# The entries of two expert mixtures in a two-layer trunk: picks multiplied between token tiles, diagonals last, and a first expert named by tile 0

## The chip, the cores and the metric

The kernel runs on one core of one Trainium2 chip. The core has five engines that run side by side and meet at semaphores: TensorE (PE in the profile, its weight loads PEld), VectorE (DVE), ScalarE (ACT), GpSimd (POOL) and SyncE (SP, which only issues transfers here). The metric is the device time of one execution in microseconds, the median over runs.

## The reference

The input is 256 tokens of width 1024, with 16 learned tokens put in front: 272 tokens. Two layers follow. The first is a convolution module (product with a gate, depthwise convolution of width 31, norm, product), then a mixture of experts. The second is differential attention, with keys and values made from the stream after layer one, then another mixture. After every sub-layer the stream is normed: x <- LayerNorm(ALPHA * x + sublayer(x)). The mixture is what matters here:

```
g_prob = softmax(x2d @ w_group + b_group)          # 4 groups
g_w, g_idx = top_k(g_prob, 1)                      # one group for each token
e_logits = (x2d @ w_expert + b_expert) of that group   # 4 experts in it
e_w, e_idx = top_k(softmax(e_logits), 2); e_w = e_w / sum(e_w)
combine = sum over both picks of one_hot(4 * g_idx + e_idx) * (g_w * e_w)
for each of the 16 experts:  out += combine[:, e] * ((silu(x2d @ w1) * (x2d @ w3)) @ w2)
```

w1 and w3 are 1024 x 512 and w2 is 512 x 1024, all float32, so an expert has 6 MB of weights.

## The kernel before

**Items.** A mixture doesn't compute every expert for every token. Each token has two picks. VectorE counts the picks of each expert, gives every pick a place, and the places of an expert are cut into items of 32 (`SLOTS`). The experts are put in an order of turns: by their counts (`key` = 16 * count + 15 - e, so no ties), the largest first, then in turn the smallest left and the largest left. In the first layer experts 0, 1 and 2 have the first three turns whatever their counts (`FIXED`), so that their weights can be loaded long before; in the second layer no turn is fixed.

**An item on TensorE** (`item`): w1 and w3 against the gathered tokens (L754), the gather of the next item's tokens by a product with its 0/1 pick matrix (`gather`, L726), two transposes of the hidden rows (L762), the transposes of the gathered tokens (`turn_gathered`, L737), and w2 (L775). ScalarE makes the silu (L1186, with a load of its function table in front of it) and moves the gathered rows; VectorE multiplies by the w3 half (L1655), copies the transposed tokens (`move_gathered`, L1644) and makes the next pick matrix (`pick_item`, L1633 to L1638). ScalarE stores the item's result to `ybuf` in DRAM.

**Weights.** SyncE loads them in halves of bricks into a ring of 9 bricks (three experts), at most four transfers in flight. An expert's w1 and w3 wait until the expert three turns earlier has done its last hidden product, and w2 until its last item. In the second layer the first expert's transfers wait for the end of the attention projection (`r_made`) and for the name of the expert with most picks (`biggest_ready`, L419); the second expert's wait for the tables.

**The entry of a mixture.** In the first layer the logits come for all three token tiles at once (128, 128 and 16 tokens). TensorE transposes the stream back to rows tile by tile (L698), four transposes to a bank, and ScalarE copies them to `tok`. VectorE ranks the logits (`post_and_route`, L1476 to L1490) and makes the 0/1 picks `Asum`. TensorE's `route` multiplies them: with ones to totals by tile (L707), and with a triangle to ranks inside the experts (L709, L711). VectorE then makes counts and keys (L1515 to L1521), in the second layer the name of the largest expert (L1525, L1526), the order of turns, the places, the first pick matrix (L1633 to L1638), the tables of items for the loops of all engines (`tab_ready` L1592, `order_ready` L1596), the weights of the picks (L1601 to L1607), the places in `ybuf` (L1621), and the pick matrix of the last item (`late_pick`, L1618). On TensorE `mixture` waits for all rows in `tok`, adds half of tile 0's residual into PSUM (`tokens`, L590), runs products that no one reads (`keep_warm`, L570; the profile shows each as two instructions), gathers and transposes the first item, and loads the table's counts.

In the second layer the row tiles come one after the other out of the attention projection (`project_rows`, L975): tile 0's logits are there while tile 1's rows are still being made. VectorE's order there is written out by hand at the end of its program (`row_stats`, `normalise`, `row_logits`), then `post_and_route(1)`.

**The closing.** The last item's rows aren't stored but multiplied straight from ScalarE's and VectorE's copies with the turned `late_pick` (`turn_late_pick` L782, `move_late_pick`, `late_rows` L597). GpSimd gathers all other rows by index from `ybuf`; TensorE adds a part of them through diagonal matrices of the pick weights (`wdiag`, and `stacked` for the 16 tokens of tile 2; L1176, L1180; `weighted_rows` L603), VectorE the rest (L1683). A norm follows.

## Time and profile before

| | |
|---|---|
| median of 3 runs | 762.78 us (762.73 to 762.9) |
| the profiled execution, its own time | 760.1 us |
| span of the profiled execution, first to last instruction | 758.3 us |
| TensorE's mean granted clock, share of full | 0.965 |
| busy: PE, PEld, DVE, ACT, POOL | 688.0, 420.8, 302.8, 210.5, 18.2 us |
| first mixture, first item to last y product | 177.9 to 380.7 us |
| second mixture, the same | 585.3 to 738.8 us |
| weight transfers of both mixtures | 120 of 1 MB |

Busy times say little about the end, since the engines overlap. The timelines and the chain of waits do: in brackets behind a row stands how long the engine was idle before the instruction, and what released it. A group of instructions in a row (x20) is given with the start of the first and the time to the end of the last.

### The profile page before, as it was taken

The numbers are of one execution on the slowest core, as the hardware profiler recorded it, in microseconds if no ns is written. First come the engines' busy times: TensorE is split into PE (matmuls) and PEld (weight loads), VectorE is DVE, ScalarE is ACT, GpSimd is POOL, SyncE is SP. The second block draws the span as 40 slices with busy tenths as digits, with TensorE's granted clock in tenths as the row PEclk, the third lists the DMA queues.
The fourth block names the chain that finished last, engine by engine and source line by source line (L and its number), as shares of the span: only waits on it lengthen the run. The fifth ranks groups of instructions, "written<-read, shape, count | busy, mean of one in ns | idle before, by whom it ended". The sixth has DMA issues, their size and how long they took to land.

```text
span 758.3 us, 18765 instructions
## 1 busy us (share of the span) xinstructions
PE 688.0 (91%) x7547; PEld 420.8 (55%) x7548; DVE 302.8 (40%) x915; ACT 210.5 (28%) x546; POOL 18.2 (2%) x22
## 2 busy tenths in 40 slices
PE   6999789978999989988699999999987999999995
PEld 5887458744545455544237747856553555554551
DVE  0899751265222222221054402767147212222226
ACT  1641341252222212221032101477321222222211
POOL 0000000020000000000200000000000000000001
PEclk9999799989999999999699999999998999999998
DMA  9999331503699799999899800000107986925944
GB/s 290 360 390 378 103 140 61 217 0 117 243 383 394 276 389 375 343 365 360 318 345 387 325 0 0 2 1 2 56 0 277 399 345 221 405 107 198 406 167 164
DMA packets 87246, 176.42 MB, mean 233 GB/s; under 512 B 7824, under 2 KB 21881, under 8 KB 87209
## 3 DMA queue, kind: packets, MB, share of 16 engines
q1 hardware_dynamic: 73200, 158.41, 56.5%
q0 software_dynamic: 2528, 9.57, 3.5%
q10 hardware_dynamic: 11481, 7.94, 3.4%
q8 instruction: 24, 0.39, 0.2%
q14 instruction: 13, 0.11, 0.0%
HBM read 164.11 MB, written 11.80 MB: 232 GB/s over the span
## 4 chain that ended last, share of the span: by engine, by line
PE 65%; DMA 17%; DVE 7%; ACT 4%; issue 3%; ACTq 2%; POOL 1%; SPq 0%; DVEq 0%; POOLq 0%
PE ps L754 14%; DMA ring<-in_moe_w 14%; PE ps L775 8%; PE ps L544 7%; PE ps L668 4%; PE ps L908 4%; PE ps L884 4%; PE ps L975 3%; PE ps L726 2%; PE ps L640 2%; PE ps L651 2%; PE ps L737 2%; PE ps L822 2%; PE ps L943 1%; DVE work L1655 1%
## 5 line engine op out<-in xcount | busy, mean ns | idle before, releaser
L754 PE MATMUL ps<-ring,work 128*32 128x256 f32 x2816 | 165.1, 387 | 20.0 <-DMA ring<-in_moe_w 10.3
L754 PEld LDWEIGHTS ps<-ring,work 128*32 128x32 f32 x2816 | 96.4, 111 | 82.4 <-issue 32.8
L1066 ACT ACTIVATE work<-ps 128x256 f32<-128x256 f32 (+6 forms) x148 | 53.2, 373 | 234.2 <-PE ps L775 100.7
L1655 DVE TENSOR_TENSOR work<-work,ps 64x256 f32<-64x256 f32 x44 | 18.7, 425 | 202.8 <-ACT work L1186 183.3
L775 PE MATMUL ps<-ring,work 128*32 128x256 f32 x1408 | 90.0, 384 | 0.0
L726 PE MATMUL ps<-tok,work 128*32 128x256 f32 (+1 forms) x928 | 65.6, 390 | 0.0
L1403 DVE SCALAR_TENSOR_TENSOR work<-work,wdw 128x272 f32<-128x272 f32 x150 | 65.1, 493 | 1.0
L544 PE MATMUL ps<-xT,ring 128*128 128x272 f32 x256 | 59.3, 393 | 1.5 <-DMA ring<-in_conv_w_pw 1.4
L775 PEld LDWEIGHTS ps<-ring,work 128*32 128x32 f32 x1408 | 38.8, 109 | 35.9 <-DVE work L1657 13.1
L544 PEld LDWEIGHTS ps<-xT,ring 128*128 128x128 f32 x256 | 48.4, 190 | 11.8 <-issue 1.5
L1186 ACT ACTIVATE work<-ps 64x256 f32<-64x256 f32 x42 | 15.8, 375 | 88.9 <-PE ps L754 88.9
L726 PEld LDWEIGHTS ps<-tok,work 128*32 128x32 f32 (+1 forms) x928 | 29.4, 111 | 18.8 <-issue 3.3
L1644 DVE COPY work<-ps 128x256 f32<-128x256 f32 x46 | 19.5, 425 | 43.6 <-PE ps L737 43.2
L1186 ACT ACT_TABLE_LOAD x21 | 26.9, 1283 | 20.2 <-issue 20.1
L668 PE MATMUL ps<-xT,ring 128*128 128x272 f32 x128 | 31.1, 407 | 0.3 <-DVE xT L1735 0.3
L975 PE MATMUL ps<-ring,work 128*128 128x512 f32 x64 | 29.9, 605 | 0.0
L908 PE MATMUL ps<-xT,ring 128*128 128x256 f32 x128 | 29.1, 383 | 0.0
L668 PEld LDWEIGHTS ps<-xT,ring 128*128 128x128 f32 x128 | 25.3, 198 | 5.8 <-DVE xT L1735 0.4
L884 PE MATMUL ps<-ring,xT 128*128 128x512 f32 x64 | 27.6, 592 | 0.0
L908 PEld LDWEIGHTS ps<-xT,ring 128*128 128x128 f32 x128 | 23.9, 190 | 4.2 <-issue 0.5
L762 PEld LDWEIGHTS ps<-const,work 64*128 64x128 f32 x88 | 8.8, 139 | 29.4 <-issue 29.4
L822 PE MATMUL ps<-work,tok 32*32 32x272 f32 x744 | 19.9, 461 | 5.1 <-issue 2.9
(267 smaller groups left out, 715.7 us busy)
## 6 DMA issues: line engine op xcount, KB each, us to landing
ring<-in_moe_w SPq DMA_DIRECT2D x120, 1024.0 KB, 12.1
ring<-in_conv_w_pw SPq DMA_DIRECT2D x12, 1024.0 KB, 11.9
ybuf<-work ACTq DMA_DIRECT2D x42, 128.0 KB
ybuf<-const POOLq DMA_DIRECT2D x2, 2560.0 KB, 11.2
ring<-in_kv_w_k SPq DMA_DIRECT2D x4, 1024.0 KB, 14.9
ring<-in_kv_w_v SPq DMA_DIRECT2D x4, 1024.0 KB, 11.2
ring<-in_attn_w_q SPq DMA_DIRECT2D x4, 1024.0 KB, 11.2
ring<-in_attn_w_o SPq DMA_DIRECT2D x4, 1024.0 KB, 10.8
```

The lines of the kernel that those rows point to most:

```text
L544: last = pe.matmul(ps[:, 2 * (c % 2) + s, 0:T0], w[:, k, s, (c % 2) * P:(c % 2 + 1) * P], xT[:, k, :], start=(k == 0), stop=(k == NC_ - 1))
L668: last = pe.matmul(ps[:, n % banks, 0:T], w[:, k, (c % 4) * P:(c % 4 + 1) * P], src[:, k, lo:lo + T], start=(k == 0), stop=(k == NC_ - 1))
L726: last = pe.matmul(ps[SLOTS * q:SLOTS * (q + 1), 2, 0:256], pick[0:rows, j, :], tok[0:rows, j, q * 256:(q + 1) * 256], start=(j == 0), sto ...
L754: last = pe.matmul(ps[SLOTS * q:SLOTS * (q + 1), 0, 0:256], xTg[:, k, :], w[:, k, (q % 2) * 256:(q % 2 + 1) * 256], start=(k == 0), stop=( ...
L775: last = pe.matmul(ps[SLOTS * q:SLOTS * (q + 1), 1, 0:256], hT[:, k, :], w2[:, k, q * 256:(q + 1) * 256], start=(k == 0), stop=(k == 3), s ...
L822: last = pe.matmul(ps[ROWS * (k % 4):ROWS * (k % 4 + 1), CONV_BANKS[i][r], 0:T0], diag(i * TAPS + k)[rows, :], glu[rows, c, k:k + T0], sta ...
L884: last = pe.matmul(ps[:, 4 + i, :], xT[:, k, j * P:(j + 1) * P], w[:, k, :], start=(k == 0), stop=(k == NC_ - 1))
L908: last = pe.matmul(q_bank(c), w[:, k, (c % 4) * P:(c % 4 + 1) * P], xT[:, k, META:T0], start=(k == 0), stop=(k == NC_ - 1))
L975: last = pe.matmul(r_bank(i, half), oT[i][:, k, :], w[:, k, :], start=False, stop=(k == HEADS - 1), skip_group_check=True)
L1066: return act.activation(dst, src, ACT.Copy)
L1186: act.activation(hs[64:128, :], ps[0:64, 0, 0:256], ACT.Silu).then_inc(sem(f"silu_ready{l}"), 1)
L1403: ins = dve.scalar_tensor_tensor(cv[:, c, :], glu[:, c, k:k + T0], tap(k, c), cv[:, c, :], ALU.mult, ALU.add)
```

## The change

Five edits, which belong to the entries of both mixtures.

- `route` of the first layer: TensorE's products of the picks are issued after the transposes of tile 1, in front of those of tile 2.
- The fillers: the first layer's are cut from 6 to 2; the second layer has 4 in front of the wait for the rows and 1 behind the residual product, where it had 6.
- Ranking by tile: `rank` is cut out of `post_and_route`. The second layer ranks tile 0 as soon as its logits are there and tile 1 later. TensorE multiplies tile 0's picks alone with ones, right behind the attention projection, and VectorE (`guess_first`) names the expert with most picks of tile 0 as the first one to load. Its key is raised by 16 * 1024 later, so that it gets the first turn.
- `move_gathered` of the first item stands in front of the weights of the picks in the second layer too, and `turn_late_pick` behind the items in both.
- The diagonals are made by ScalarE after the items, behind the copy of the turned late pick, where it made them before the first item.

```diff
...
         work = sb("work", [P, 7104])
-        small = sb("small", [P, 804])
+        small = sb("small", [P, 820])
...
-        LATE_BANK = (4, 7)
+        LATE_BANK = (4, 4)
...
         big = sm(1)
+        first_of = sm(16)
+        TILE_PROD = 1100
...
-                if l == 0:
-                    turn_late_pick(l)
+                turn_late_pick(l)
                 tokens(1, 0)
...
                         last.then_inc(sem("tok_turned"), 1)
-                route(l)
+                    if j == 1:
+                        route(l)
...
                 n = TILES[l]
-                pe.wait_ge(sem("picks_ready"), l + 1)
+                pe.wait_ge(sem("picks_ready"), (1, 3)[l])
                 pe.matmul(ps[:, 6, 0:16 * n], cst("ones"), Asum[:, 0:n, :], start=True, stop=True).then_inc(sem("totals_ready"), 1)
...
                 pe.sem_inc(sem(f"y_ready{l}"), 1)
+                if l == 1:
+                    keep_warm(2, 4)
                 pe.wait_ge(sem("tok_ready"), 6 if l == 0 else 10)
                 tokens(0, 0)
-                keep_warm(2, 6)
+                keep_warm(2, 2 if l == 0 else 1)
                 gather(l, 0, True, range(TILES[l]))
...
                 tokens(0, 1)
-                if l == 1:
-                    turn_late_pick(l)
                 pe.wait_ge(sem("tab_ready"), l + 1)
...
             project_rows(1, 1, range(6, HEADS))
+            pe.wait_ge(sem("picks_ready"), 2)
+            pe.matmul(ps[:, 6, 0:16], cst("ones"), Asum[:, 0:1, :], start=True, stop=True).then_inc(sem("totals_ready"), 1)
             logits_of(1, 0)
...
-                if l == 1:
-                    move_late_pick()
-                act.wait_ge(sem("weights_ready"), l + 1)
...
-                                       scale=wts[0:rows, c, 2:3]).then_inc(sem("weights_turned"), 1)
+                def diagonals():
+                    act.wait_ge(sem("weights_ready"), l + 1)
+                    for j in range(2):
+                        for c in range(2):
+                            act.activation(wdiag[:, 2 * j + c, :], ident, ACT.Copy, scale=wts[:, c, j:j + 1]).then_inc(sem("weights_turned"), 1)
+                    if l == 0:
+                        rows = T0 - 2 * P
+                        for c in range(2):
+                            act.activation(stacked[32 + 32 * c:32 + 32 * c + rows, :], ident[0:rows, 0:rows], ACT.Copy,
+                                           scale=wts[0:rows, c, 2:3]).then_inc(sem("weights_turned"), 1)
...
                     move(y_late[:, q * 256:(q + 1) * 256], ps[SLOTS * q:SLOTS * (q + 1), 1, 0:256]).then_inc(sem("y_late_ready"), 1)
-                if l == 0:
-                    move_late_pick()
+                move_late_pick()
+                diagonals()
                 combine(l)
...
+            ranked = []
+            def rank(l, lo, hi):
+                n = hi - lo
+                G = lg[:, lo:hi, 0:4]
...
+                of_rank(Asum, 2.0, ALU.is_lt).then_inc(sem("picks_ready"), 1)
+                begin(of_rank(AA[:, 0], 0.0, ALU.is_equal))
+                ranked.append((made_gmax, begin(of_rank(AA[:, 1], 1.0, ALU.is_equal))))
+            def guess_first():
+                dve.wait_ge(sem("totals_ready"), 2)
+                step(dve.scalar_tensor_tensor(key, ps[:, 6, 0:16], float(EXPERTS), cst("last_minus_e"), ALU.mult, ALU.add))
+                step(dve.tensor_reduce(big, key, AX, ALU.max))
+                dve.tensor_copy(biggest_i[0:1, 0:1], big[0:1, 0:1]).then_inc(sem("biggest_ready"), 1)
+                step(dve.tensor_scalar(first_of, key, big, float(EXPERTS * 1024), ALU.is_equal, ALU.mult))
+                step(dve.tensor_tensor(first_of, first_of, cst("last_minus_e"), ALU.add))
             def post_and_route(l):
...
                     step(dve.tensor_copy(lg[:, 0:n, :], ps[:, 7, 64:64 + 20 * n].rearrange("p (n e) -> p n e", e=20)))
+                if l == 0:
+                    rank(l, 0, n)
+                made_gmax, made_AA = ranked[-1]
                 G = lg[:, 0:n, 0:4]
-                quads = lg[:, 0:n, :].rearrange("p n (a e) -> p (n a) e", e=4)
...
-                made_AA = begin(of_rank(AA[:, 1], 1.0, ALU.is_equal))
                 after(made_gmax)
...
                     step(dve.tensor_copy(turn_of[:, 0:fixed], turns[:, 0:fixed]))
-                dve.wait_ge(sem("totals_ready"), l + 1)
+                dve.wait_ge(sem("totals_ready"), (1, 3)[l])
                 step(dve.tensor_reduce(counts, ps[:, 6, 0:16 * n].rearrange("p (n e) -> p e n", e=16), AX, ALU.add))
...
-                made_key = begin(dve.scalar_tensor_tensor(key, counts, float(EXPERTS), cst("last_minus_e"), ALU.mult, ALU.add))
+                made_key = begin(dve.scalar_tensor_tensor(key, counts, float(EXPERTS), cst("last_minus_e") if fixed else first_of, ALU.mult, ALU.add))
                 made_live16 = begin(dve.tensor_scalar(live_, counts[:, fixed:], 0.0, None, ALU.is_gt))
...
                 if not fixed:
-                    step(dve.tensor_reduce(big, key, AX, ALU.max))
-                    dve.tensor_copy(biggest_i[0:1, 0:1], big[0:1, 0:1]).then_inc(sem("biggest_ready"), 1)
                     normalise(1, 1)
...
                 dve.tensor_copy(tab[0:1, l, ORDER:], table[0:1, ORDER:]).then_inc(sem("order_ready"), 1)
-                if l == 0:
-                    move_gathered(l, 0, True)
+                move_gathered(l, 0, True)
...
                 n = dve.value_load(tab[0:1, l, EXPERTS:EXPERTS + 1], min_val=MIN_ITEMS, max_val=MAX_ITEMS)
-                if l == 1:
-                    move_gathered(l, 0, True)
                 with dve.Fori(0, n) as g:
...
             row_logits(0)
+            rank(1, 0, 1)
+            guess_first()
             row_stats(1, 1)
...
             row_logits(1)
+            rank(1, 1, 2)
             post_and_route(1)
...
             combine(1)
```

## Rows read from the trace of the kernel before

**Rows 1.** The page's chain of waits: share of the span by engine.

```profile
PE 65%; DMA 17%; DVE 7%; ACT 4%; issue 3%; ACTq 2%; POOL 1%; SPq 0%; DVEq 0%; POOLq 0%
```

**Rows 2.** Chain of waits in order of time: start us, length us, what.

```profile
181.85 1.28 ACT L1186
...
259.23 3.50 PE ps L754 x64
...
263.49 8.22 DMA ring<-in_moe_w
...
359.32 12.47 DMA ring<-in_moe_w
```

**Rows 3.** Timeline, first mixture's entry: start, length, instruction, idle before and its releaser.

```profile
161.74 4.53 PE L698 MATMUL ps<-const,xT 128*128 128x128 f32 x20 [2.26 <-ACT xT L1138]
...
166.61 0.21 DVE L1515 TENSOR_REDUCE small<-ps 128x16 f32<-128x48 f32 x1 [2.84 <-PE ps L707]
...
167.94 5.31 PE L570 MATMUL ps<-const 128*128 128x512 f32 x12
...
171.83 0.26 DVE L1637 TENSOR_TENSOR work<-work 128x96 f32<-128x96 f32 x1
...
173.18 1.64 PE L726 MATMUL ps<-tok,work 128*32 128x256 f32 x24
...
177.94 3.66 PE L754 MATMUL ps<-ring,work 128*32 128x256 f32 x64 [1.26 <-issue]
...
179.89 1.28 ACT L1176 ACTIVATE work<-const,small 128x128 f32<-128x128 f32 x4 [4.56 <-DVE small L1622]
...
183.15 0.38 ACT L1186 ACTIVATE work<-ps 64x256 f32<-64x256 f32 x1
...
184.13 0.31 PE L762 MATMUL ps<-const,work 64*128 64x64 f32 x2 [1.52 <-DVE work L1655]
```

**Rows 4.** Timeline, second mixture's entry.

```profile
563.39 0.69 DVE L1828 BATCH_NORM_STATS2 small<-tok 128x6 f32<-128x512 f32 x1 [4.15 <-ACT tok L1066]
...
567.27 0.33 DVE L1476 TENSOR_TENSOR work<-small 128x160 f32<-128x160 f32 x1
...
569.46 0.64 PE L707 MATMUL ps<-small,const 128*128 128x32 f32 x2 [2.77 <-DVE small L1490]
...
570.33 0.59 PE L711 MATMUL ps<-small,const 128*128 128x16 f32 x2
...
572.31 43.35 SPq L353 DMA_DIRECT2D ring<-in_moe_w  x18
...
574.68 5.92 PE L570 MATMUL ps<-const 128*128 128x512 f32 x12
...
577.22 0.23 DVE L1637 TENSOR_TENSOR work<-work 128x64 f32<-128x64 f32 x1
...
580.03 0.16 DVE L1596 CAST tab<-small 1x17 int32<-1x17 f32 x1
...
585.33 3.66 PE L754 MATMUL ps<-ring,work 128*32 128x256 f32 x64 [1.30 <-DVE work L1644]
...
591.78 0.59 PEld L775 LDWEIGHTS ps<-ring,work 128*32 128x32 f32 x16 [0.40 <-DMA ring<-in_moe_w]
```

**Rows 5.** Windows of TensorE: us, busy (instructions), granted clock, DMA share, GB/s.

```profile
161.00:166.00 5.00, 4.26 (x20) 0.50 0.00 0
166.00:168.00 2.00, 2.00 (x13) 0.93 0.00 0
...
575.00:577.00 2.00, 2.00 (x4) 0.78 1.03 388
```

**Rows 6.** Timeline of the closings, first layer, then second.

```profile
382.00 0.48 ACT L1066 ACTIVATE work<-ps 32x384 f32<-32x384 f32 x1 [0.42 <-PE ps L782]
...
384.86 1.99 PE L603 MATMUL ps<-work 128*128 128x512 f32 x4
...
744.07 0.75 DVE L1683 SCALAR_TENSOR_TENSOR work<-work,small 128x512 f32<-128x512 f32 x1 [1.77 <-DMA work<-ybuf,pos_i]
```

54 lines of the change are left out of this document (23 added, 31 removed).

## The prediction

> **What bounds the kernel.** I read first the page's chain of waits: TensorE stands on 65% of it, DMA on 17%, VectorE on 7% [rows 1]. A delay in front of TensorE is therefore paid in full, unless a wait for weights follows that swallows it. The second view is the chain in order of time over the first mixture [rows 2]: from the entry to 263 us TensorE with small waits, then nine pieces of weight transfer from 263.49 us on, the last of them starting at 359.32. The reader should ask what started those transfers: the piece before them is TensorE's at 259.23, whose end freed bricks of the ring. So an earlier entry moves the transfers with it; they don't absorb it. The second mixture has almost no DMA on the chain. Third I read the timelines of both entries, from the last transposes to the second weight product [rows 3, 4], asking of each engine what it stood behind. What is seen there is queue order: fillers, transposes and diagonals ahead of work whose data are there.
>
> **First entry: route between tiles.** 20 transposes run from 161.74 us, 0.22 us each; VectorE, done with its picks, is idle for 2.84 us before it reads the totals at 166.61 [rows 3]. After 12 of the 20 the route can start at 161.74 + 12 x 0.22 = 164.4 us. The array runs there at the lower of its two levels, 1.2 GHz [rows 5], so I price the product as the second layer's at that level, 0.64 us [rows 4], and a hand-over of 0.1: totals read at 165.1, 1.5 us earlier (bounds 1.3 to 1.8, as the product takes 0.3 to 0.8). VectorE's chain to the first pick follows: 172.09 - 1.5 = 170.6.
> What is late now is tile 2: its eight transposes start after the whole route, 1.46 us in the second layer (569.46 to 570.92 [rows 4]), some more with three tiles, so at 166.1 instead of 164.4, and the tokens are complete about 1.4 us later. Behind them on TensorE stand the residual product, the fillers and the gather. The fillers fall from 12 instructions to 4: 8 x 0.44 = 3.5 us less (5.31 us for 12 [rows 3]). Net the gather starts 3.5 - 1.4 = 2.1 us earlier, at 171.1, with the pick there. From gather to first item it is 177.94 - 173.18 = 4.76 us, and nothing in that is touched: first item at 175.9, **2.0 us** earlier (bounds 1.3, if tile 2 costs 2.2, to 2.5, where the pick is the last to come).
>
> **First entry: diagonals last.** ScalarE makes six scaled identities from 179.89 us, when VectorE has the weights, and only then loads the table for the silu, 181.85 to 183.13 [rows 2, 3]. The first hidden product ended at 181.60, so the silu at 183.15 was 1.55 us late, and TensorE's next product waited until 184.13. Without them the table is loaded long before, and I take **1.5 us** (bounds 0.5, if the second pick, which keeps its place behind the weights, holds the second gather instead; and 1.55).
> Where they go: behind ScalarE's copy of the late picks, which ends at 382.48 [rows 6]. Six at 0.32 us (1.28 for four) end at 384.4; TensorE's first product with them begins at 384.86. So nothing, with 0.45 us of cover; the square root's table load behind them, 1.28 us, is done at 385.7, and its operand needs these products, which end at 386.85. In the second closing the row gather is what is waited for until 744.07, 1.77 us of VectorE's time [rows 6]; four diagonals and the four products that turn the late picks (no longer ahead of the first item) are worth less than 2 us in all on two engines side by side, so I put 0, at most 0.3. The late picks' other PSUM bank, the scratch at 1100 and 16 more columns cost no instruction.
>
> **Second entry: tile 0's picks.** VectorE was idle for 4.15 us up to 563.39 [rows 4]. Ranking both tiles took it from 567.27 to 569.46; one tile, the same steps on half the elements, is between half of that and all of it; I take 1.7 us, near all, since the steps are short and wait for each other. Put into the idle stretch, the picks come before TensorE has finished the projection whose copy is counted at 563.39, so its new wait is over when it gets there; behind it stand tile 1's logits and transposes, later by one product, 0.3 to 0.6 us. Then VectorE waits for that product and names the expert in five steps of about 0.2: tile 1's statistics, and roots, normalising and logits behind them, come **0.6 us late**. The second ranking gives back 0.5 and the naming that was in the way about 0.3: picks, tables and the pick for the gather come at about the old times, 577.45 for the pick, 580.19 for the order (-0.3 to +0.6).
> Six transfers now start before the table is made. First issue was 572.31, 2.85 us after the totals product began; that product moves to 562.6, so the issue comes at 564.7 to 565.5. The first expert's last half was used 19.5 us after the first issue, and the product waited 0.40 us for it [rows 4]; now it lands by 585. The second expert is still named by the tables, as the queue runs dry or a little before.
>
> **Second entry: TensorE's queue.** The gather stood behind twelve fillers, 574.68 to 580.60, although the pick was there at 577.45 [rows 4]. Now eight run from 571.1, in time in which TensorE waited for the tokens, and two behind the residual product. At 2.4 GHz throughout, the pick would limit the gather, 577.5; at 1.2 throughout it would start at 581.4, later than now. The mean level was 0.78 in 575 to 577 [rows 5]; with TensorE running from 571.1 on I take the middle: half of the eight at 0.86 us, half at 0.43, then four at 0.43: 576.3, then 578.1 for the gather. From there the first entry's 4.76 us hold, less 0.55 for 16 gather products in place of 24, since neither the turned late picks nor VectorE's weights stand before the first item's copy any more: first item at 582.3, not 585.33: **3.0 us** (bounds 0, at 1.2 GHz; 3.5). The table is there 2.1 us before that. Of the 0.40 us wait for weights I count **0.2**. The copy moved ahead of the weights puts the second pick behind both, 5.2 us after the copy as in the first entry, 0.2 later than the second gather wants it: **-0.2**.
>
> **Order.** The router worked out on the reference's inputs gives expert 9 the most picks, by tile 0 (103, next 93) and by all tokens (220, next 205): seven items of 32. The order of experts stays as it is, and seven items cover the second expert's transfers.
>
> **Sum.** 2.0 + 1.5 + 3.0 + 0.2 - 0.2 = 6.5 us. The profiled execution took 760.1 us (758.3 of span), so 753.6; the median of the runs lies 2.7 us above it, which I carry: 762.78 - 6.5 = **756.3 us**. All low bounds together (1.3, 0.5, 0, 0, -0.2, and 0.3 for the closings) leave 1.3 us: 761.5; all high ones (2.5, 1.55, 3.5, 0.4, 0) 7.95: 754.8.
>
> **Rivals.** (a) *The level doesn't rise in the first entry.* With fewer fillers the array could stay at 1.2 GHz: the residual product starts 1.0 us ahead of the fillers' 167.94, so now at 166.9 + 1.4 = 168.3; it and the fillers are six at 0.86 = 5.2 us, the gather comes at 173.5 and is 1 us longer, the first item at 179.3, 1.4 us late; the silu's 1.5 us make the entry worth nothing: 762.78 - 3.0 = 759.8 us. For it: through 161 to 166 us, with transposes alone, the level is 0.50. Against: it is 0.93 on the mean of 166 to 168, so it rose by 166.3, with transposes and one route product behind it [rows 5].
> The Trainium skill ("TensorE: Matmul & The Clock Gate", Part 4: PE-mode transpose) says that transposes don't count as activity the way other products do. By that rule (a) is likelier, 759.8 us against 756.3; the trace's rise speaks against it.
> (b) *The second entry gives nothing*, because its fillers run at 1.2 GHz: 762.78 - 3.5 = 759.3 us. For it: the level was still below full in 575 to 577. Against: TensorE now runs from 571.1, and two fillers fewer stand there.
> (c) *The closings cost.* If the first layer's six diagonals and the table load behind them get on the way, 1.9 + 1.3 = 3.2 us: 756.3 + 3.2 = 759.5. Against: the cover counted above.
> (d) *Slower: tile 0 names a minor expert.* One with a single item has some 7.3 us of products (585.33 to 591.78, and the last one's 0.9 [rows 4]), which end near 589.6. The next expert is named by the tables at 580.2; its transfers start a little later and its last half comes into use 19.5 us after that, near 600.5: TensorE waits up to 11 us, and 762.78 - 6.5 + 11 = 767.3 us. It decides from 6.5 us of waiting on; a first expert of two items or more stays below. Against: the counts above.
>
> **Chances.** Forecast 0.70 (own range 755.2 to 757.6), (a) 0.09, (b) 0.09, (c) 0.05, (d) 0.03, anything else that eats the gain 0.04. 755.0 to 759.5 holds the forecast, (b) and (c), a little over 8 in 10. Within 0.2%, 1.5 us, about what a measurement of this kernel can tell from no change: 0.05, from the last case and the edge of (a); slower 0.04, from (d) and the rest; faster 0.91.
>
> **What would show it.** First layer: totals read near 165.1 us; gather near 171.1; the silu just behind the first hidden product, no table load between; the long run of transfers from near 260, not shorter. Second layer, with 3.5 us off all its times: first transfer some 7 us closer to the projection, statistics of tile 1 0.6 us later, the gather 2.4 us and the first item 3.0 us closer to the projection's end, no wait for DMA in that item; closings of the same length. Wrong, if a gather stays where it is, if the level during an entry's fillers is 0.5 throughout, or if the transfers of 263 us don't move.

## The result, and the profile after

The changed kernel took 755.55 us (median of 6 runs, 753.47 to 756.85), the kernel before 762.75 us beside it: a ratio of 0.9898 (0.9865 to 0.9932), so about 1% faster, with an interval that lies below 1. That is 7.2 us between the medians and 7.8 by the ratio (5.2 to 10.3 by its interval), where 6.5 was forecast. The profiled execution took 755.76 us, of which 753.9 are span, 4.4 less than in the profile before. That difference of two single executions holds more than the change: GpSimd's first scaling product comes 2.43 us later, and the first mixture from its second item to its last product is 1.87 us shorter. So the kernels are compared by stretches.

Two stretches carry the comparison. *First entry*: from GpSimd's first scaling product of the first mixture (155.00 us before, 157.43 after) to the second item's first hidden product. *Second entry*: from TensorE's first transpose of tile 0's rows to the second item's first hidden product in the second mixture. The expectations below count the second entry from the last projection products (31.90 us before, 27.94 after); that gives nearly the same, 3.96 for 3.95, but that later mark moves in some kernels. The last column runs from the end of the last y product to the end of the issue of the last output transfer, 2.1 us before the span's end.

| us | first entry | second entry | last product to the end |
|---|---|---|---|
| before | 32.29 | 40.14 | 17.30 |
| after | 30.14 | 36.19 | 17.05 |

Timeline of the changed kernel, first mixture's entry; the rows answer to [rows 3]:

```profile
164.18 2.82 PE L699 MATMUL ps<-const,xT 128*128 128x128 f32 x12 [1.81 <-ACT xT L1141]
...
167.40 0.21 DVE L1536 TENSOR_REDUCE small<-ps 128x16 f32<-128x48 f32 x1 [1.19 <-PE ps L708]
...
167.97 1.03 PE L699 MATMUL ps<-const,xT 128*16 128x128 f32 x8
...
169.72 1.12 PE L592 MATMUL ps<-tok,const 128*128 128x512 f32 x2 [0.72 <-ACT tok L1069]
...
170.68 1.88 PE L572 MATMUL ps<-const 128*128 128x512 f32 x4
...
172.93 1.64 PE L727 MATMUL ps<-tok,work 128*32 128x256 f32 x24 [0.37 <-DVE work L1655]
...
175.46 0.16 DVE L1615 CAST tab<-small 1x17 int32<-1x17 f32 x1
175.60 0.42 DVE L1662 COPY work<-ps 128x256 f32<-128x256 f32 x1
...
176.55 1.28 ACT L1188 ACT_TABLE_LOAD   x1 [1.48 <-issue]
...
178.28 5.08 PE L755 MATMUL ps<-ring,work 128*32 128x256 f32 x64 [1.86 <-issue]
...
183.43 0.38 ACT L1188 ACTIVATE work<-ps 64x256 f32<-64x256 f32 x1 [5.59 <-PE ps L755]
...
184.41 0.31 PE L763 MATMUL ps<-const,work 64*128 64x64 f32 x2 [0.18 <-DVE work L1671]
```

Counted from the scaling, the gather (L727) came 2.68 us earlier and the first item (L755) 2.09. The silu's table now loads ahead of the first product and the silu follows it at once, as forecast. But that product took 5.08 us where it took 3.66. Windows of TensorE in the same execution (us, busy, granted clock, DMA share, GB/s) show why:

```profile
167.00:169.00 2.00, 2.00 (x16) 0.86 0.00 0
...
176.00:178.00 2.00, 0.42 (x1) 0.95 0.00 0
178.30:181.30 3.00, 3.00 (x32) 0.51 0.02 5
181.30:183.40 2.10, 2.10 (x45) 1.00 0.00 0
```

From 176.42 us TensorE waited 1.86 us for the counts of the tables, which its sequencer loads ("issue") once the copy of the order (L1615, 175.46) has ended. In that wait the array fell to 1.2 GHz, and the product began there. What the diagonals gave, the product took back.

Timeline of the changed kernel, second mixture's entry, beside [rows 4]:

```profile
562.32 0.29 PE L1040 MATMUL ps<-small,const 128*128 128x16 f32 x2
562.65 0.18 DVE L1500 SCALAR_TENSOR_TENSOR small<-ps,const 128x16 f32<-128x16 f32 x1 [1.75 <-PE ps L1040]
563.06 0.14 DVE L1502 CAST biggest_i<-small 1x1 int32<-1x1 f32 x1
563.59 0.69 DVE L1844 BATCH_NORM_STATS2 small<-tok 128x6 f32<-128x512 f32 x1
564.24 25.79 SPq L355 DMA_DIRECT2D ring<-in_moe_w  x12
565.39 1.07 PE L991 MATMUL ps<-wr,xT 128*128 128x20 f32 x8 [1.41 <-ACT xT L1069]
568.76 0.64 PE L708 MATMUL ps<-small,const 128*128 128x32 f32 x2 [2.30 <-DVE small L1486]
570.07 5.50 PE L572 MATMUL ps<-const 128*128 128x512 f32 x8
576.08 0.22 DVE L1655 TENSOR_TENSOR work<-work 128x64 f32<-128x64 f32 x1
577.21 1.07 PE L727 MATMUL ps<-tok,work 128*32 128x256 f32 x16
578.88 0.16 DVE L1615 CAST tab<-small 1x17 int32<-1x17 f32 x1
581.32 3.66 PE L755 MATMUL ps<-ring,work 128*32 128x256 f32 x64 [1.17 <-issue]
588.54 1.69 PE L755 MATMUL ps<-ring,work 128*32 128x256 f32 x28
```

The first transfer is issued 11.89 us behind the row transposes (19.78 before), and w2 of the first expert is awaited no more. From the row transposes the gather came 3.15 us earlier (24.86 us against 28.01) and the first item 3.83.

The chain in order of time (start, length, what) shows the first mixture's transfers starting at 263.75, that is 2.17 us earlier from the scaling than [rows 2], and little shorter: 107.58 us to the end of the piece at 359, 108.30 before.

```profile
263.75 8.36 DMA ring<-in_moe_w
...
359.17 12.16 DMA ring<-in_moe_w
```

Timeline of the closings, first layer, then second; answers to [rows 6]:

```profile
380.77 1.26 ACT L1178 ACTIVATE work<-const,small 128x128 f32<-128x128 f32 x4
382.06 0.64 ACT L1182 ACTIVATE work<-const,small 16x16 f32<-16x16 f32 x2
...
383.24 1.99 PE L605 MATMUL ps<-work 128*128 128x512 f32 x4
...
738.51 2.27 PE L605 MATMUL ps<-work 128*128 128x512 f32 x4
739.75 0.75 DVE L1699 SCALAR_TENSOR_TENSOR work<-work,small 128x512 f32<-128x512 f32 x1 [1.24 <-DMA work<-ybuf,pos_i]
```

The diagonals are done in time, 0.54 us ahead of the first product with them: the first closing is as long as before, 14.91 us from the last product to the transposes behind it against 14.94.

### The profile page after: what moved, and what is told of

It reads as the page before. It is cut to its first block, busy times and chain, and to the rows that moved or that the text cites. A ratio compares the mean times of both kernels' runs of the same rounds, so it can differ in the third digit from the quotient of the medians.

```text
span 753.9 us, 18759 instructions
## 1 busy us (share of the span) xinstructions
PE 687.5 (91%) x7539; PEld 422.6 (56%) x7540; DVE 304.4 (40%) x925; ACT 210.5 (28%) x546; POOL 18.2 (2%) x22
## 2 busy tenths in 40 slices
DMA packets 87246, 176.42 MB, mean 234 GB/s; under 512 B 7824, under 2 KB 21881, under 8 KB 87209
## 4 chain that ended last, share of the span: by engine, by line
PE 68%; DMA 17%; DVE 6%; ACT 4%; issue 3%; ACTq 2%; POOL 1%; SPq 0%; DVEq 0%; POOLq 0%
PE ps L755 15%; DMA ring<-in_moe_w 14%; PE ps L776 8%; PE ps L546 7%; PE ps L669 4%; PE ps L909 4%; PE ps L885 4%; PE ps L976 3%; PE ps L727 3%; PE ps L641 2%; PE ps L652 2%; PE ps L738 2%; PE ps L823 2%; PE ps L579 1%; PE ps L944 1%
## 5 line engine op out<-in xcount | busy, mean ns | idle before, releaser
L755 PE MATMUL ps<-ring,work 128*32 128x256 f32 x2816 | 164.8, 386 | 20.3 <-issue 10.3
L755 PEld LDWEIGHTS ps<-ring,work 128*32 128x32 f32 x2816 | 96.3, 111 | 83.4 <-issue 33.5
L727 PE MATMUL ps<-tok,work 128*32 128x256 f32 (+1 forms) x928 | 64.6, 385 | 0.4 <-DVE work L1655 0.4
L546 PE MATMUL ps<-xT,ring 128*128 128x272 f32 x256 | 61.9, 406 | 1.1 <-DMA ring<-in_conv_w_pw 1.1
L546 PEld LDWEIGHTS ps<-xT,ring 128*128 128x128 f32 x256 | 50.3, 197 | 12.0 <-DVE xT L1382 1.1
L727 PEld LDWEIGHTS ps<-tok,work 128*32 128x32 f32 (+1 forms) x928 | 29.2, 110 | 18.4 <-issue 1.8
L669 PE MATMUL ps<-xT,ring 128*128 128x272 f32 x128 | 32.5, 420 | 0.0
L669 PEld LDWEIGHTS ps<-xT,ring 128*128 128x128 f32 x128 | 26.2, 206 | 5.9
L909 PEld LDWEIGHTS ps<-xT,ring 128*128 128x128 f32 x128 | 23.9, 190 | 4.2 <-issue 0.5
L823 PE MATMUL ps<-work,tok 32*32 32x272 f32 x744 | 18.9, 443 | 3.7 <-issue 3.2
```

What stands on the lines that cost most here:

```text
L546: last = pe.matmul(ps[:, 2 * (c % 2) + s, 0:T0], w[:, k, s, (c % 2) * P:(c % 2 + 1) * P], xT[:, k, :], start=(k == 0), stop=(k == NC_ - 1))
L669: last = pe.matmul(ps[:, n % banks, 0:T], w[:, k, (c % 4) * P:(c % 4 + 1) * P], src[:, k, lo:lo + T], start=(k == 0), stop=(k == NC_ - 1))
L727: last = pe.matmul(ps[SLOTS * q:SLOTS * (q + 1), 2, 0:256], pick[0:rows, j, :], tok[0:rows, j, q * 256:(q + 1) * 256], start=(j == 0), sto ...
L755: last = pe.matmul(ps[SLOTS * q:SLOTS * (q + 1), 0, 0:256], xTg[:, k, :], w[:, k, (q % 2) * 256:(q % 2 + 1) * 256], start=(k == 0), stop=( ...
L823: last = pe.matmul(ps[ROWS * (k % 4):ROWS * (k % 4 + 1), CONV_BANKS[i][r], 0:T0], diag(i * TAPS + k)[rows, :], glu[rows, c, k:k + T0], sta ...
L909: last = pe.matmul(q_bank(c), w[:, k, (c % 4) * P:(c % 4 + 1) * P], xT[:, k, META:T0], start=(k == 0), stop=(k == NC_ - 1))
```

## Experiments

Unless a kernel is said to stand on the kernel before, its edit is made on the changed one. Stretches are of the profiled execution of each. Each batch of runs had the kernel before beside it, with medians from 761.43 to 763.49 us; ratios are against those.

| us | first entry | second entry | last product to the end | median (runs) |
|---|---|---|---|---|
| e10, e16: before again | 32.64, 32.61 | 39.66, 40.42 | 17.29, 17.24 | 760.6, 760.21 (1 each) |
| e11: before, third | 32.28 | 39.89 | 21.52 | 765.02 (1) |
| e4: changed again | 30.06 | 36.36 | 17.30 | 754.76 (6) |
| e1: first layer alone | 30.16 | 40.69 | 17.33 | 760.91 (12) |
| e2: second layer alone | 32.26 | 37.41 | 17.36 | 756.4 (10) |
| e5: diagonals first | 30.03 | 36.44 | 17.08 | 753.99 (1) |
| e3: fillers ahead of the item | 32.20 | 36.18 | 16.96 | 754.45 (6) |
| e9: level held | 28.05 | 37.80 | 17.23 | 752.66 (6) |
| e12: level held, first entry | 28.03 | 37.35 | 17.35 | 753.14 (6) |
| e6: named by all picks | 31.04 | 41.27 | 17.41 | 760.32 (1) |
| e7: naming alone | 32.54 | 39.23 | 16.98 | 759.89 (1) |
| e18: fillers behind | 31.31 | 38.95 | 17.23 | 757.84 (1) |
| e13: second closing alone | 32.61 | 40.30 | 22.25 | 761.89 (12) |
| e14: second closing undone | 30.02 | 42.38 | 17.02 | 761.38 (12) |
| e8: a minor expert named | 30.32 | 38.09 | 17.28 | 775.9 (1) |
| e15: level held, both entries | 28.03 | 39.78 | 16.97 | 754.55 (12) |
| e17: the same, fewer fillers | 27.41 | 37.90 | 17.13 | 752.03 (6) |

### Both kernels again (e4, e10, e11, e16)

No edit.

> The changed kernel once more, for the size. By the two marks of its first trace it gains 2.15 + 3.96 = 6.1 us, 0.80%; by its first timing 1.02% (interval 0.68 to 1.35). Theory: the marks hold, and the rest of the first timing came from stretches that the change doesn't touch: 0.7 to 0.9%. Rival: a real gain of 1.5 us more outside the entries: 1.0% or above again, with the marks as before.

> The kernel before once more, for one more profile of it: the marks inside its trace, and the stretches outside the entries. Theory: the marks of the entries repeat (32.3 and 31.9 us), and the stretch of weight transfers behind the first entry (193.45 us from second item to the last product in its first trace, 191.1 to 192.2 in the five other traces) comes out between 191 and 194, as a scatter of the transfers. Rival: it is 193.4 again and the change shortens that stretch by some 1.6 us too.

> The kernel before, profiled once more, to see in which stretch its executions differ. Theory: the second entry, with its fillers on the path, is the stretch that a lower granted clock lengthens: if the span's mean clock is below 0.962, the stretch from the last projection products to the second item is over 33 us instead of 31.9 and the rest is as in the other profiles within 0.5 us. Rival: the lower clock is spread over the projections and items, which grow by 1 to 3 us, and the second entry stays at 31.5 to 32.

> The kernel before, profiled a fourth time. Theory: the stretch from the last item to the end is either 17.3 us or some 4 us longer with the level at 1.2 GHz from the wait for the row gather on; all other stretches stay within 1 us of the first profile. Rival: another stretch grows by over 1.5 us.

The gains repeat: 2.1 to 2.6 us in the first entry, 3.3 to 4.2 in the second. The ratio of e4, 0.9892 (0.9852 to 0.9932), is the rival's 1% and not the theory's 0.8%, but its interval holds both. Beside the experiments the kernel before ran 83 times, with a median of 762.7 us; the changed one's 12 runs, the result's and e4's, have 755.5. In e10 the stretch from the first mixture's second item to its last product is 193.01 us, in e11 191.79 and in e16 192.48, where the first profile had 193.45 and the changed kernel's two have 191.58 and 191.72: it scatters from execution to execution. In e16 the end is the short one, as expected. In e11 both the theory and the rival missed: neither the second entry nor the projections were longer, but the stretch behind the last product was, by 4.2 us. Timeline of e11 there:

```profile
744.58 2.08 PE L603 MATMUL ps<-work 128*128 128x512 f32 x2 [0.86 <-DMA work<-ybuf,pos_i]
...
752.59 3.78 PE L603 MATMUL ps<-xT,work 128*128 128x512 f32 x4
```

Windows of e11 (us; busy PE, PEld, DVE, ACT and POOL; granted clock, DMA share, GB/s):

```profile
741.50:743.50 2.00, 2.00 (x5) 0.48 (x3) 0.75 (x1) 0.19 (x1) 0.97 (x2) 1.00 0.88 246
743.50:745.50 2.00, 1.14 (x2) 0.50 (x2) 0.80 (x2) 0.00 (x0) 0.00 (x0) 0.73 1.00 369
745.50:747.50 2.00, 2.00 (x3) 0.50 (x2) 1.35 (x3) 0.00 (x0) 0.00 (x0) 0.50 0.40 164
```

While TensorE waited for the gathered rows the array fell to 1.2 GHz, and every product of the closing then took near twice its time. 28 of the 83 runs of the kernel before had a mean clock below 0.960, with a median of 765.6 us; none of the 12 of the changed kernel had. The other 55 have a median of 761.6: 6.1 us above the changed kernel, which is the sum of the two entries (2.15 + 3.95). The line at 0.960 is a rough one: e11, with the long closing, stands at 0.961, and runs without a profile don't tell in which stretch their clock was low.

### One layer at a time (e1, e2)

```diff
 # e1, on the kernel before: route, fillers and diagonals of the first layer as changed
-                route(l)
+                    if l == 0 and j == 1:
+                        route(l)
...
-                keep_warm(2, 6)
+                keep_warm(2, 2 if l == 0 else 6)
...
 # e2: these three undone in the first layer
```

> The first layer's edits alone (route between tiles, two fillers, diagonals last) on the kernel before. Measured by a mark inside the trace: from GpSimd's first scaling product to the second item's first hidden product, 32.29 us before and 30.14 us with the whole change. Theory: the array's level falls to 1.2 GHz inside the first item because eight filler instructions are gone, so the first hidden product takes about 5.1 us instead of 3.66 and the entry gives 2.1 us, not 3.5: mark 30.1, time 0.3% below the kernel before. Rival: the slow first item of the changed kernel's one trace was an accident of that run; then the product takes 3.66, the mark is 28.7 and the time 0.46% below. In either case the second mixture's mark (from the last projection products to the second item's first product, 31.90 us before) stays at 31.9.

> The second layer's edits alone (ranking by tile, naming by tile 0, fillers, first copy ahead of the weights, late picks and diagonals behind the items). Second mixture's mark 31.90 us before, 27.94 with the whole change. Theory: the two entries don't touch each other: mark 27.9, first mixture's mark 32.3 as before, time 0.5% below the kernel before. Rival, the prediction's term of 3.0 us with 0.2 and -0.2: mark 28.9, time 0.4% below.

e1 gave 2.1 us in the first entry, none in the second, and 0.9975 (0.9945 to 1.0005) against the kernel before. e2 gave 2.7 us in the second, none in the first, and 0.9921 (0.9893 to 0.9949). The entries don't depend on each other. But e2's runs gained 0.8%, some 6 us, where its profile's entry has 2.7 and theory and rival had 0.5 and 0.4%; 5 of e1's 12 runs have a mean clock below 0.960 and none of e2's 10, so the loss of the low-clock runs goes with the second layer's edits. In e2's profile the last logits (1.68 us, not 1.07) and eight fillers (6.29, not 5.50) ran at the lower level: the second entry's gain varies by a microsecond with it.

### What the diagonals' place is worth, and the level (e5, e3, e9, e12)

```diff
 # e5: the first layer's diagonals ahead of its first item again
+                if l == 0:
+                    diagonals()
                 def item(g, buf, turn):
...
 # e3: four more filler instructions ahead of the first layer's first item
                 tokens(0, 1)
+                if l == 0:
+                    keep_warm(2, 2)
                 pe.wait_ge(sem("tab_ready"), l + 1)
...
 # e12: e3, and fillers among the transposes of tile 0
                     for q in range(2):
+                        if j == 0:
+                            keep_warm(2, 2)
...
 # e9: e12, and fillers between the last logits and the second route
             logits_of(1, 1)
+            keep_warm(2, 2)
             route(1)
```

> The changed kernel with the first layer's diagonals ahead of the first item again. The prediction gave their move 1.5 us: then the first mixture's mark is 31.6 instead of 30.1. Rival: with the first hidden product at 1.2 GHz, ending 5.1 us after its start, ScalarE is through with diagonals and table load (about 3.2 us behind the weights, near 182.9 on the changed kernel's own times) before the product ends at 183.4: mark 30.1, and the move is worth nothing as long as the level falls there.

> The changed kernel with two more fillers (four instructions, 1.7 us) behind the first layer's second residual product, in the 1.86 us in which TensorE waits for its sequencer to load the counts. Theory (the level falls for want of work): the level stays at full, the first hidden product takes 3.66 us instead of 5.08, first mixture's mark 28.7 instead of 30.1, time 0.2% below the changed kernel. Rival 1: the level falls anyway, mark 30.1. Rival 2: the fillers hold the first item: mark 30.5 to 31.8.

> The changed kernel with fillers wherever TensorE is idle in front of low stretches: two ahead of each of tile 0's two groups of transposes and two in the gap before the first item (first layer), two ahead of the route (second layer). Theory (the level falls for want of work, and the low level is what the first entry still pays): the transposes and the route run at full level and come about 1.2 us earlier, the first hidden product takes 3.66 us and not 5.1, first mixture's mark 27.5 us (30.1 in the changed kernel); in the second layer the gather is held by the pick and the tables instead of by fillers at half level, mark 27.6 to 27.9 (27.94); time about 2.8 us, 0.4%, below the changed kernel. Rival: the fillers hold the work behind them and the level falls anyway: first mark 30 to 32, time no better.

> The kernel with four fillers ahead of the first layer's transposes and four ahead of its first item, without the pair ahead of the second layer's totals product. Theory: the first entry keeps its 28.0 us from the scaling to the second item (30.1 in the changed kernel), since the first hidden product runs at the full level; the second entry goes back to that of the changed kernel, 36.2 us from the row transposes to the second item (37.8 with the pair): 1.5 us quicker than with the pair and 2 to 3.5 quicker than the changed kernel, 751 to 753 us. Rival: the pair's loss was chance of that one profile; then the second entry stays near 37.8 or the time near 752.7.

With the diagonals back in front (e5) the first entry is 30.03 us, as without: during the first product's 5 us VectorE gets the weights done, and ScalarE makes the diagonals and loads the silu's table. In e3 the first product took 3.66 us, but the entry was no shorter than before the change, for two reasons: in that execution the level rose late, and the added fillers ran up to the first item, which then came 24.33 us from the scaling. Timeline of e3:

```profile
169.79 3.62 PE L572 MATMUL ps<-const 128*128 128x512 f32 x4
173.34 1.94 PE L727 MATMUL ps<-tok,work 128*32 128x256 f32 x24
...
176.97 1.88 PE L572 MATMUL ps<-const 128*128 128x512 f32 x4
...
178.78 3.66 PE L755 MATMUL ps<-ring,work 128*32 128x256 f32 x64
```

The fillers take 3.62 us, 1.88 in the changed kernel's timeline above: this is the prediction's case (a). The same late rise stands in e6 and e18 (gather 18.5 and 18.6 us from the scaling, 18.9 in e3), whose first entries are the changed kernel's, and the early one (15.5) in six others. Without the added fillers the first item of e6 and e18 came at 23.2 and 23.4 us, so they cost e3 about 1 us: its second rival, in part. e9 and e12 hold the level from the transposes on. Timeline of e9:

```profile
169.73 1.64 PE L729 MATMUL ps<-tok,work 128*32 128x256 f32 x24 [0.56 <-DVE work L1660]
...
175.11 3.66 PE L757 MATMUL ps<-ring,work 128*32 128x256 f32 x64 [0.16 <-issue]
```

Window of TensorE in e9:

```profile
164.00:167.00 3.00, 2.29 (x17) 1.00 0.00 0
```

Now the gather waits for the pick alone, the first product takes 3.66 us, and the entry is 28.0 us, 2.1 below the changed kernel. From the first item to the second it takes 7.86 us, 9.35 in the kernel before: the 1.5 us forecast for the diagonals is there once the level is. e3, e6 and e18, where the product took 3.66 us too, have 7.86 to 7.91 there. Against the kernel before e9 is at 0.9854 (0.9819 to 0.989), the best ratio of all; e12, with the same first entry, is at 0.9887 (0.9861 to 0.9914). In both the second entry was longer than expected. In e12 it stayed 1.2 us longer than the changed kernel's, so the pair that e9 adds there isn't all that made it 37.8. As in e2 the level fell during the last logits (1.68 us, not 1.07), and the fillers took 6.29 us; why in these executions isn't settled.

### What the second entry's gain hangs on (e6, e7, e18, e13, e14)

```diff
 # e6: both tiles ranked together, first expert named by all picks, as before
-            rank(1, 0, 1)
-            guess_first()
...
 # e7, on the kernel before: ranking by tile and guess_first alone
+            rank(1, 0, 1)
+            guess_first()
...
 # e18: all six fillers behind the residual product again
-                if l == 1:
-                    keep_warm(2, 4)
...
-                keep_warm(2, 2 if l == 0 else 1)
+                keep_warm(2, 2 if l == 0 else 6)
...
 # e14: late picks and diagonals ahead of the second layer's first item again
                 tokens(0, 1)
+                if l == 1:
+                    turn_late_pick(l)
...
+                if l == 1:
+                    move_late_pick()
+                    diagonals()
                 def item(g, buf, turn):
...
 # e13: the kernel before with these two behind the items, nothing else
```

> The changed kernel with the first expert of the second mixture named by the picks of both tiles again; the queue edits of that entry stay. Theory: the entry needs both parts: the transfers start near 572 again and the last half of the first expert comes into use 19.5 us later, so the second item starts when it did before: second mixture's mark about 31.3 us (27.94 in the changed kernel, 31.90 before), with waits for DMA inside the first item. Rival: the transfers are quick enough and the queue alone gives the gain: mark 28 to 29.

> The kernel before with only the naming by tile 0's picks: rank per tile, the early totals product and the five naming steps; TensorE's fillers, the late picks' place and the first layer stay as before. My theory: naming matters only as a cover for the transfers that an earlier entry would else outrun, and takes the naming steps off VectorE's later chain; with twelve fillers still ahead of the gather the second entry gains little: the 0.40 us wait for weights and at most 1.0 us from VectorE's earlier chain, so 0.4 to 1.4 us from the last projection products to the second item (31.90 us before, 27.94 in the changed kernel): 30.5 to 31.5. Rival: the naming is what the second entry's 3.96 us come from: below 29.5. The first layer's marks as before: 32.3 us from the scaling to the second item.

> The changed kernel with the second entry's twelve filler instructions all behind the residual product again, as before the change. Theory: then they end behind the pick as they did, the gather starts 1 to 3 us later in this stretch, and the second entry is 37.5 to 39.5 us from the row transposes to the second item (36.2 in the changed kernel, 40.1 before). Rival: the level rises no later and TensorE has the time anyway, so that the stretch stays within 0.5 us of 36.2: the fillers' place is worth nothing.

> The kernel before with one part: the second layer's late picks are turned, and its diagonals made, in its closing and no longer ahead of its first item. Theory: in the closing TensorE then has more to do just before it waits for the row gather, the level doesn't fall there, and the runs with a mean clock below 0.960 (14 of 43 of the kernel before) vanish; the median falls by 1 to 2 us, 760 to 761.5, with 0.3 to 0.7 us of it from the second entry. Rival: the low clocks come from the second entry's fillers; then runs below 0.960 stay at a third and the median stays within 0.7 us of the kernel before.

> The changed kernel with that one part undone: the second layer's late picks and diagonals stand ahead of its first item again. Theory: the second entry is 0.5 to 1.5 us longer (four products on TensorE and four diagonals on ScalarE are back ahead of the first silu), and a third of the runs have a mean clock below 0.960 again, with some 4 us more: median 757 to 759. Rival: no run falls below 0.960, and the median is 755.5 to 757.

Two of the three parts were run alone, and each gives the second entry almost nothing: the naming (e7) 39.23 us and the late picks' place (e13) 40.30, where the four profiles of the kernel before have 39.7 to 40.4; the fillers' place alone wasn't run. Each part left out costs, against the changed kernel's 36.2 us: the naming (e6) 5.1 us, the fillers' place (e18) 2.8, the late picks' (e14) 6.2. Each is one execution, and with the whole second entry e2 and e12 have 37.4, so each cost may be a microsecond less. For there are three things behind one another in front of the first item, and each is the last when the other two are gone. Without the naming it is the weights (timeline of e6):

```profile
585.59 2.74 PE L755 MATMUL ps<-ring,work 128*32 128x256 f32 x32 [2.49 <-DMA ring<-in_moe_w]
```

With the fillers behind the residual product it is they, not the pick (timeline of e18):

```profile
573.50 5.95 PE L572 MATMUL ps<-const 128*128 128x512 f32 x12
579.38 1.07 PE L727 MATMUL ps<-tok,work 128*32 128x256 f32 x16
```

And with the late picks in front it is VectorE, which makes them after the weights of the picks; TensorE waits 2.47 us for them and 1.73 more behind them; in the second wait the level falls (0.86 in the window 580 to 581, 0.50 in the next), and the first product takes 6.41 us, 2.75 of the 6.2 (timeline of e14):

```profile
579.58 0.62 PE L784 MATMUL ps<-const,work 128*32 128x128 f32 x4 [2.47 <-DVE work L1644]
...
581.93 6.41 PE L756 MATMUL ps<-ring,work 128*32 128x256 f32 x64 [1.73 <-issue]
```

The expectation had 0.5 to 1.5 us for e14.

On the other question, whether the rearranged closing keeps the level up at the end, the theory fell. e13 has that closing, and yet 5 of its 12 runs are below 0.960, and its ratio is 0.9999 (0.9964 to 1.0035); in its profile, of 768.78 us, TensorE waits 1.17 us for the rows, the level falls, and the stretch is 22.25 us (timeline of e13):

```profile
748.30 2.08 PE L603 MATMUL ps<-work 128*128 128x512 f32 x2 [1.17 <-DMA work<-ybuf,pos_i]
```

What goes with it is that wait: 0.86 to 1.17 us in the six profiles of the kernel before, e1 and e13; between none and 0.62 in ten profiles that keep the naming and the late picks' new place (the changed kernel's two, e2, e3, e5, e9, e12, e15, e17, e18), whose kernels had no run below 0.960 in 60. e8, 0.39 us, keeps both too; its one run, at 0.956, has long waits elsewhere. e6 and e7, with one run each, have 0.67 and 0.66. e14 has 0.70, and 6 of 12 runs below; there the product of 6.41 us lowers the mean too. The wait is shorter mainly because TensorE comes to it later: the product in front of it ends 4.16 us behind the last y product in the kernel before, e1, e7 and e14, and at 4.58 to 4.88 where the late picks are turned in the closing. The product that needs the rows starts at 4.81 to 5.25 us in every profile but e13's, where it is 5.76. Why the rows were late there, and what the naming does to them, stays open.

### A minor expert named (e8)

```diff
-                step(dve.tensor_reduce(big, key, AX, ALU.max))
+                step(dve.scalar_tensor_tensor(first_of, key, 300.0, key, ALU.is_lt, ALU.mult))
+                step(dve.tensor_reduce(big, first_of, AX, ALU.max))
```

> The changed kernel, but the expert that is named ahead of the table is one with a single item (number 10); the outputs stay the reference's, since only the order of the experts changes. The prediction's case (d): the first expert's products end about 7.3 us after the first item, the next expert is named only by the table, and its last half is used 19.5 us after its first issue: TensorE waits for it up to 11 us in the second mixture's first items, so near 766 us against 755.5, with the wait seen as DMA on TensorE's weight load behind the first item. Rival: the table is there early enough, or the first transfers run so quickly when nothing else is under way, that the wait stays below 4 us: under 760 us.

775.9 us, 20 above the changed kernel, where the theory had 11 at most. Timeline of e8, second mixture:

```profile
597.11 3.22 PE L755 MATMUL ps<-ring,work 128*32 128x256 f32 x32 [5.00 <-DMA ring<-in_moe_w]
...
608.32 3.64 PE L755 MATMUL ps<-ring,work 128*32 128x256 f32 x32 [4.32 <-DMA ring<-in_moe_w]
...
614.78 3.64 PE L755 MATMUL ps<-ring,work 128*32 128x256 f32 x32 [2.82 <-DMA ring<-in_moe_w]
```

The mechanism of case (d) is there, but it is not one wait: the second expert's halves are late one after another, 12.1 us of waiting in the three rows, and behind each wait the array is at 1.2 GHz, so that 32 products take 3.2 to 3.6 us where 64 took 3.66. The stretch from the second item to the last product grows from 146.2 to 164.5 us.

### The level in the second entry (e15, e17)

```diff
 # both on e12; e17 has 1 and 2 in place of 3 and 5
             turn_rows(1, 1)
+            keep_warm(2, 3)
             logits_of(1, 1)
+            keep_warm(2, 5)
             route(1)
```

> The kernel with fillers ahead of the first layer's transposes and first item, and now also three and five fillers in TensorE's two waits of the second entry (ahead of tile 1's last logits, 1.4 us, and behind them, 2.3 us). Theory: what is left in the second entry is the level: logits and fillers run at 2.4 GHz, the gather waits for the pick and not for the fillers, 35.0 to 35.6 us from the row transposes to the second item (36.2 in the changed kernel, 37.35 with the level held in the first entry alone); with the first entry's 28.0 us the time is 750 to 752 us. Rival: the fillers push the logits or the totals product, and the stretch is 36 us or more.

> As the kernel with the level held in both entries, but two and four filler instructions in the two waits instead of six and ten: 0.9 and 1.7 us at the full level, which fit into 1.4 and 2.3 us. Theory: the level stays at 2.4 GHz from the projection to the first item, logits and route come when their data come, the gather waits for the pick: 34.8 to 36.0 us from the row transposes to the second item, with the first entry's 28.0 us 749.5 to 752 us. Rival: the level falls a stretch later, in the wait ahead of the first item, as in the run with more fillers, and the stretch is 37 us or more: over 752.5 us.

Both missed. In e15 the fillers (two instructions each, counted there as one) pushed the totals product to 19.24 us from the row transposes, from 16.41. In e17 they fit (logits at 13.04 us and totals at 16.41, both as in the changed kernel), and the gather waited for the pick alone, but the item starts no sooner: 28.99 us from the row transposes, 28.97 in the changed kernel (24.86 + 4.11). What it waits for is VectorE's order of the experts, whose copy starts 2.46 us before the item (2.44 in the changed kernel). With more idle time in front of it the level falls there. Timeline of e17:

```profile
569.56 1.07 PE L729 MATMUL ps<-tok,work 128*32 128x256 f32 x16 [1.50 <-DVE work L1661]
...
574.55 5.35 PE L757 MATMUL ps<-ring,work 128*32 128x256 f32 x64 [2.06 <-issue]
```

Its median is still 752.03 us, 0.9878 (0.9835 to 0.9921), with a first entry of 27.4. e9, e12 and e17 have medians 1.6 to 3.5 us below the changed kernel's two, but by their ratios (0.9854, 0.9887, 0.9878, against 0.9898 and 0.9892) the intervals overlap: that holding the level makes the whole faster still isn't shown, only that the first entry is 2.0 to 2.7 us shorter. A filler in front of the second layer's first item wasn't tried.

## Why the prediction came out as it did

The direction was right, and most of the mechanisms. By the stretches the entries gave 6.1 us where the sum has 6.5, with two terms mis-sized in opposite ways, yet the runs gained 7.2 to 7.8. So two steps failed: the 1.5 us for the diagonals, which came to 0.1, and the 0 for the closings, as far as the runs go beyond the entries.

- **Route between tiles, 2.0 us.** 2.09 measured, but by another route than the sum's. The gather gained more than forecast, 2.68 us. The tables were then the bound, and from gather to first item it took 5.35 us where the prediction carried over 4.76. The first item starts 2.67 us after the copy of the order has ended; in e9, where fillers keep TensorE going up to it, 2.69, and in the kernel before 3.11.
- **Diagonals last, 1.5 us.** This step failed: first item to second item took 9.29 us against 9.35, so about 0.1. The silu came when it should, but the prediction carried over the first product's 3.66 us from a kernel in which TensorE came to it by twelve fillers and a wait of 1.26 us. Now it was idle for 1.86 us in front, and the product ran at 1.2 GHz for 3 us of 5.08. e9 shows the 1.5 us under a level that holds, e5 that the diagonals' place is worth nothing under one that falls.
- **Second entry, 3.0 us.** 3.95 in the two profiles compared, with the 0.2 for the DMA wait in it and without the -0.2, since the second gather (584.79) didn't wait for its pick; over the four profiles of the kernel before and the six with this second entry whole (e2 to e5, e12 and the first) it is 2.3 to 4.2, so the term was low for most executions and not for all. The step "at about the old times" was too careful: the last logits ran at the full level (1.07 us against 1.49), and the second ranking and the naming were off the chain, so the fillers started 17.72 us from the row transposes, not at 18.57 as the sum has it (571.1 - 552.53). They ran about half at either level, as the prediction chose. What it didn't see is how much hung on the late picks' move: it counted 0.55 us for eight gather products fewer and nothing for the late picks, where without that move VectorE's late picks and the level behind them would have cost 5 to 6 (e14).
- **Closings, 0.** Right for the two profiles (14.91 and 17.05 us against 14.94 and 17.30). But the sum was made on one execution of the kernel before, and a third of its runs have a clock below 0.960, which none of the changed kernel's has. In the two profiles with a long second closing (e11 at 0.961, e13, whose second entry is as before, at 0.952) it costs 4.2 and 5 us. The median gain is 7.2 us with all runs, 6.1 without those below 0.960. That the long closing is what all of them have, and so the rest of the gain, is likely but not shown; and the interval of each ratio alone would hold the entries' 6.1 us.
- **Rival (a)** isn't excluded: in three of nine profiles with this first entry the level didn't rise ahead of the fillers. Its price was too high, since then it doesn't fall in front of the item either: 31.0 and 31.3 us against 30.1 (e3's 32.2 has its added fillers in it). The Trainium skill ("TensorE: Matmul & The Clock Gate", Part 4: PE-mode transpose) says that transposes don't count as busy time in the way other products do; the traces agree that transposes alone leave the level at 0.50 [rows 5], and with fillers among them it was 1.00 (e9).
- **Rivals (b) and (c)** fell by the stretches above. **(d)** didn't occur, and e8 prices it at 20 us, not 11.

## What to carry to other kernels

When filler products are cut, look at what the array does in the next wait: with twelve fillers the kernel before waited 1.26 us and kept its clock, with four the changed one waited 1.86 us and lost it, and the product behind it paid 1.4 us. Parts of a change that remove waits standing behind one another can't be priced one by one; ask of each what would be last if it alone were missing. And profile the kernel before more than once: a stretch that is short in three executions and long in the fourth belongs in the range.

## What the runs showed of the hardware

The granted clock isn't a function of the program alone. With the same instructions in the first entry it rose behind the first route product in six profiles (10.1 us from the scaling in the changed kernel's) and 8 us later or more, at the end of the fillers or in the gather, in three. In the second closing of the kernel before it fell in a wait of 0.86 us in one execution and stayed up through 0.92 and 0.97 in three others.
